# An MLP split into two stages with its features in DRAM, and both products by seven products instead of eight

**Trace summary.** How to read it: one execution, slowest core, us unless ns; L and a number is a source line. 1 busy time by engine, 2 the same in 40 slices (tenths; PEclk the granted TensorE clock), 3 DMA queues, 4 the chain that set the end, 5 groups by cost and what they waited for, 6 DMA issues and landing times.

```text
span 1319.4 us, 20407 instructions
## 1 busy us (share of the span) xinstructions
PE 1304.3 (99%) x7495; PEld 1207.0 (91%) x7495; DVE 699.8 (53%) x1076; ACT 570.7 (43%) x1068; POOL 450.3 (34%) x541
## 2 busy tenths in 40 slices
PE   8999999999999999999999999999999999999998
PEld 6999989999999998889988998999899989998986
DVE  6478842222222236557566566656665666566257
ACT  6355534111111144336445544654455446445433
POOL 4002682000000001004466456645754575467010
PEclk9999999999999999999999999999999999999999
DMA  8211001110111125321110111011101110110152
GB/s 255 100 34 33 22 28 38 49 48 33 48 49 48 41 70 177 128 106 39 64 64 0 64 64 64 0 64 64 55 9 64 64 35 28 64 64 32 65 183 104
DMA packets 23638, 84.42 MB, mean 64 GB/s; under 512 B 3202, under 2 KB 3282, under 8 KB 23562
## 3 DMA queue, kind: packets, MB, share of 16 engines
q1 hardware_dynamic: 17968, 64.30, 14.1%
q0 software_dynamic: 5472, 19.12, 4.5%
q10 hardware_dynamic: 146, 0.27, 0.1%
HBM read 74.38 MB, written 10.39 MB: 64 GB/s over the span
## 4 chain that ended last, share of the span: by engine, by line
PE 94%; DVE 3%; ACT 2%; DMA 1%; issue 1%; SPq 0%; DVEq 0%; ACTq 0%
PE ps L1930 20%; PE ps L1553 19%; PE ps L1554 19%; PE ps L1555 19%; PE ps L1803 9%; PE ps L1574 2%; PE ps L1963 2%; DVE pr L1181 1%; PE ps L1811 1%; ACT pr L783 1%; DMA xrow<-in_x_prompt 1%; PE ps L1777 1%; PE ps L1720 0%; DVE pr L1219 0%; DVE pr L1214 0%
## 5 line engine op out<-in xcount | busy, mean ns | idle before, releaser
L1553 PE MATMUL ps<-xn,wr 128*128 128x384 f32 (+1 forms) x1360 | 447.6, 329 | 0.0
L1554 PE MATMUL ps<-xn,wr 128*128 128x384 f32 (+1 forms) x1360 | 445.4, 327 | 0.0
L1555 PE MATMUL ps<-xn,wr 128*128 128x384 f32 (+1 forms) x1360 | 445.3, 327 | 0.0
L1553 PEld LDWEIGHTS ps<-xn,wr 128*128 128x128 f32 x1360 | 256.4, 188 | 1.0
L1554 PEld LDWEIGHTS ps<-xn,wr 128*128 128x128 f32 x1360 | 256.4, 189 | 0.6
L1555 PEld LDWEIGHTS ps<-xn,wr 128*128 128x128 f32 x1360 | 256.2, 188 | 0.0
L633 POOL TENSOR_TENSOR acc<-acc,tmp 128x512 f32<-128x512 f32 x160 | 239.5, 1519 | 46.6 <-ACT tmp L959 44.7
L1405 DVE TENSOR_TENSOR acc<-acc,ps 128x512 f32<-128x512 f32 x216 | 143.3, 684 | 37.8 <-PE ps L1930 31.3
L959 ACT ACTIVATE tmp<-ps 128x512 f32<-128x512 f32 x168 | 97.2, 597 | 150.8 <-PE ps L1930 120.3
L1930 PE MATMUL ps<-wdh,wfh 128*128 128x512 f32 x392 | 130.3, 390 | 0.0
L1930 PE MATMUL ps<-wdl,wfh 128*128 128x512 f32 x392 | 130.1, 390 | 0.0
(11 more groups left out here) (292 smaller groups left out, 1848.6 us busy)
## 6 DMA issues: line engine op xcount, KB each, us to landing
raw<-in_weights SPq DMA_DIRECT2D x78, 512.0 KB, 3.8
wdf<-in_weights SPq DMA_DIRECT2D x28, 512.0 KB, 4.1
xrow<-in_x_prompt SPq DMA_DIRECT2D x8, 512.0 KB, 8.7
xr<-in_x_prompt POOLq DMA_DIRECT2D x8, 512.0 KB, 5.7
residual_rows<-h POOLq DMA_DIRECT2D x8, 512.0 KB, 3.0
hb<-residual_rows POOLq DMA_DIRECT2D x8, 512.0 KB, 10.8
out_y_prompt<-hb SPq DMA_DIRECT2D x7, 512.0 KB, 2.6
g<-in_vectors POOLq DMA_DIRECT2D x3, 512.0 KB, 4.8
```

The costliest lines, as they stand in the source:

```text
L1553: pe.matmul(out, wh, rh, start=(i == 0), stop=False)
L1554: pe.matmul(out, wh, rl, start=False, stop=False)
L1555: mm = pe.matmul(out, wl, rh, start=False, stop=(i == last))
```

**Starting point.**

| | before |
|---|---|
| median time | 1320.04 us |
| span of the profiled execution | 1319.4 us |
| TensorE matmul busy | 1304.3 us (99%), 7495 instructions |
| TensorE weight load busy | 1207.0 us (91%) |
| VectorE / ScalarE / GpSimd busy | 699.8 / 570.7 / 450.3 us |
| share of TensorE in the chain that ended last | 94% |
| GpSimd add of 128x512 into `acc` | 1519 ns each, 160 of them |
| DMA | 84.42 MB, mean 64 GB/s |

**Computes.**

```python
def finish_layer(x, attn_o, pool_z, ga, gp, w_attn_up, w_pool_up, w_out,
                 g_post_mix, g_pre_mlp, g_post_mlp, w_mlp_up, w_mlp_down):
    ...
    h = x + rms_norm(m @ w_out, g_post_mix)
    f = jnp.square(jax.nn.relu(rms_norm(h, g_pre_mlp) @ w_mlp_up)) @ w_mlp_down
    return h + rms_norm(f, g_post_mlp)
```

**Modification.** The MLP becomes two stages. Stage one computes all 32 feature tiles, in 16 pairs, by the seven products: a weight pair is a 2x2 block (four k tiles by one feature tile each), and the 1,088 rows are halved into 2 x 544, which go through as two matmuls of 272 columns for each weight tile. Row sums S1 to S4 are made once, weight sums T1 to T4 for each pair by GpSimd. The squared features go to DRAM. For the first three pairs products 1 and 2 are run ahead of the rest. Stage two reads the features back in 8 blocks of four feature tiles; each of the seven products sums two tiles in PSUM (six matmuls of 512 columns) before it is added to `acc`. Its weight sums are VectorE's and its feature sums GpSimd's. The last block runs row tile by row tile.

```diff
+HALF = ROWS // 2
+QC = HALF // 2
+N_PAIR = DFF // P // 2
+N_DOWN = DFF // P // 4
+AHEAD = 3
...
+            def product_natmul(number, bank, k, part, source, early, first, last):
+
+                for c in range(2):
+                    mm = pe.matmul(ps[:, bank + c, 0:QC], up_weight(number, k, early)[part],
+                                   up_source(number, k)[source][:, c * QC:(c + 1) * QC], start=first, stop=last,
+                                   skip_group_check=True)
+                return mm
+
+            def up_product(number, bank):
+                for k in range(4):
+                    product_natmul(number, bank, k, 0, 0, None, k == 0 and number not in (2, 3), False)
+                    product_natmul(number, bank, k, 0, 1, None, False, False)
+                    mm = product_natmul(number, bank, k, 1, 0, None, False, k == 3)
+                mm.then_inc(product_n[number], 1)
...
+            pe.wait_ge(n2_hi, 6)
+            pe.wait_ge(e_free, 7)
+            up_early(0, 1, 0)
+            n_turn(7)
+            pe.wait_ge(e_free, 8)
+            up_early(1, 1, 2)
+            pe.wait_ge(u_copy, 1)
+            up_early(0, 2, 0)
+            n_turn(8)
+            pe.wait_ge(u_copy, 2)
+            up_early(1, 2, 2)
+            pe.wait_ge(e_free, 9)
+            up_early(2, 1, 4)
+            pe.wait_ge(u_copy, 3)
+            up_early(2, 2, 4)
...
+            def down_product(number, i):
+
+                s, t = TERMS[number]
+                bank = (DB if number in (5, 3, 2) else DA)[i]
+                for kt in range(2):
+                    sh, sl_ = sl[s][:, 0, kt, i * P:(i + 1) * P], sl[s][:, 1, kt, i * P:(i + 1) * P]
+                    th, tl = sl[t][:, 0, kt, :], sl[t][:, 1, kt, :]
+                    pe.matmul(ps[:, bank, :], sh, th, start=kt == 0 and number in (1, 5, 2), stop=False, skip_group_check=True)
+                    pe.matmul(ps[:, bank, :], sh, tl, start=False, stop=False, skip_group_check=True)
+                    mm = pe.matmul(ps[:, bank, :], sl_, th, start=False, stop=kt == 1, skip_group_check=True)
+                mm.then_inc(product_n[number], 1)
```

The order of VectorE in a down block (`down_low` subtracts 1,024 columns for a low part, `weight_sum` is a sum of 1,024 columns, `right_add` adds 512 columns of PSUM to `acc`):

```diff
+            with dve.Fori(1, LAST) as b:
+                down_low(b, "T4")
+                down_low(b, "A22")
+                sample_add(b)
+                down_low(b + 1, "B11")
+                down_low(b + 1, "A11")
+                down_low(b + 1, "B12")
+                down_low(b + 1, "smp")
+                for i in range(4):
+                    right_add(b, 5, i)
+                weight_sum(b + 1, "T1")
+                for i in range(4):
+                    right_add(b, 6, i)
+                weight_sum(b + 1, "T2")
+                down_low(b + 1, "T1")
+                down_low(b + 1, "S1")
+                for i in range(4):
+                    right_add(b, 3, i)
+                down_low(b + 1, "B22")
+                weight_sum(b + 1, "T4")
+                down_low(b + 1, "S2")
+                down_low(b + 1, "T2")
+                for i in range(4):
+                    right_add(b, 7, i)
+                down_low(b + 1, "S4")
+                down_low(b + 1, "B21")
+                weight_sum(b + 1, "T3")
+                down_low(b + 1, "T3")
+                down_low(b + 1, "S3")
+                down_low(b + 1, "A12")
```

More of the change, by code:

```diff
@@ L463, in _, with up_unit, first_half @@
[L463 to L471, removed]
+            def up_unit(n, s):
+                sp.dma_start(raw[:, s, :], I["weights"][n + U_M]).then_inc(raw_in[s], 16)
+            def first_half(w):
+                sp.wait_ge(ut_sum, w * 4 + 8)
+                if not isinstance(w, int) or w + 2 >= AHEAD:
+                    sp.wait_ge(w_lo, w + 2 + U_M)
+                up_unit(w * 2 + 4, 0)
@@ new lines, in _ @@
+            up_unit(3, 1)
+            for w in range(AHEAD):
+                first_half(w)
+                hidden_out(w, "c22")
+                hidden_out(w, "c21")
+                second_half(w)
+                hidden_out(w, "c12")
+            for w in range(AHEAD, N_PAIR - 2):
+                first_half(w)
+                hidden_out(w, "c11")
+                hidden_out(w, "c22")
+                hidden_out(w, "c21")
+                second_half(w)
+                hidden_out(w, "c12")
@@ new lines, in _, with hidden_sum @@
+            pool.wait_ge(n_r, RT)
+            for w in range(AHEAD):
+                up_sums(w)
+            with pool.Fori(AHEAD, N_PAIR) as w:
+                up_sums(w)
+            def hidden_sum(n, item):
+                place = sf[item][:, :, :]
+                if isinstance(n, int) and n == 0:
+                    pool.wait_ge(product_n[3], N_PAIR)
+                else:
+                    pool.wait_ge(product_n[{"S1": 5, "S2": 6, "S4": 3, "S3": 7}[item]], n * 4 + N_PAIR)
+                if item == "S1":
+                    pool.wait_ge(f0_in, n * 16 + 16)
+                    pool.wait_ge(f1_in, n * 16 + 16)
+                    one = pool.tensor_tensor(place, down_raw("A21"), down_raw("A22"), ALU.add)
+                elif item == "S2":
+                    pool.wait_ge(s_sum, n * 4 + 1)
+                    one = pool.tensor_tensor(place, sf["S1"][:, :, :], down_raw("A11"), ALU.subtract)
+                elif item == "S4":
+                    pool.wait_ge(s_sum, n * 4 + 2)
+                    one = pool.tensor_tensor(place, down_raw("A12"), sf["S2"][:, :, :], ALU.subtract)
+                else:
+                    one = pool.tensor_tensor(place, down_raw("A11"), down_raw("A21"), ALU.subtract)
+                one.then_inc(s_sum, 1)
@@ L661, in _ @@
+            down_pool(0, True)
+            with pool.Fori(1, LAST) as b:
+                down_pool(b)
+            for i in range(3):
+                for x, number in enumerate((1, 2, 4)):
+                    left_add(LAST, number, i, 3 * i + x, False)
             pool.wait_ge(moved_out, 16 * 3)
@@ L887, in _ @@
+                one.then_inc(n2_hi, 1)
             for e in range(2, KD):
                 split(U_E + e)
-            split(U_M)
             act.wait_ge(m_lo, 2 * NC_)
@@ new lines, in _ @@
+            sums_high(E_S3, xf[:, 0:4, HALF:], n2_lo, RT)
+            m1_copy(2, 4, 2)
+            sums_high(E_S2, xf[:, 0:4, 0:HALF], xs_sum, 1)
+            hidden11(2, 4, 0)
+            t14_high(0)
+            sums_high(E_S1, xf[:, 4:8, HALF:], n2_lo, RT)
+            b22_high(0)
+            sums_high(E_S4, xf[:, 4:8, 0:HALF], xs_sum, 2)
+            for w in range(AHEAD):
+                if w + 1 == AHEAD:
+                    b1_high(w + 1)
+                t23_high(w + 1)
+                hidden(w, "C22")
+                t14_high(w + 1)
+                hidden(w, "C21")
+                b22_high(w + 1)
+                hidden(w, "C12")
@@ new lines, in _, with y_root @@
+            down_highs(0)
+            with act.Fori(1, LAST) as b:
+                down_high(b, "T4")
+                down_high(b, "A22")
+                for i in range(4):
+                    down_copy(b, 1, i, i)
+                down_highs(b)
+            def y_root(m):
+                r = Y_SEQ[m]
+                q = lanes(r)
+                if r == RT - 1:
+                    act.wait_ge(y_fold, 1)
+                    act.activation(two(ysq[q, :]), ps[q, 6:8, :], ACT.Square, accum_out=rstat[q, 0, r:r + 1]).then_inc(y_sq, 1)
+                else:
+                    i = r % 4
+                    act.wait_ge(d_add[3 if r < 4 else 7], 4 * LAST + i + 1)
+                    if i < 3:
+                        act.wait_ge(d_pool, N_COPY * LAST + 3 * i + (2 if r < 4 else 3))
+                    else:
+                        act.wait_ge(d_direct, 2)
@@ new lines, in _ @@
+            t14_low(0)
+            sums_low(E_S1, 4, HALF, 3)
+            up_add(0, "U3")
+            b22_low(0)
+            sums_low(E_S4, 4, 0, 4)
+            for w in range(AHEAD):
+                if w:
+                    up_add(w, "U2", w)
+                    up_add(w, "U3")
+                if w + 1 == AHEAD:
+                    b1_low(w + 1)
+                t23_low(w + 1)
+                up_add(w, "C22")
+                up_add(w, "C21")
+                t14_low(w + 1)
+                up_add(w, "C12")
+                b22_low(w + 1)
@@ new lines, in _ @@
+            down_low(0, "T2")
+            for name in f_out:
+                dve.wait_ge(f_out[name], 16 if name == "c11b" else 16 * (N_PAIR - 1) if name == "c11" else 16 * N_PAIR)
+            sample_add(0, True)
+            down_low(0, "S2")
+            for i in range(4):
+                right_add(0, 5, i, True)
+            down_low(0, "S4")
+            for i in range(4):
+                right_add(0, 6, i, True)
+            weight_sum(0, "T3")
+            down_low(0, "T3")
+            down_low(0, "S3")
@@ new lines, in _ @@
+            for i in range(4):
+                right_add(0, 3, i)
+            down_low(0, "A12")
+            for i in range(4):
+                right_add(0, 7, i)
```

(85 more changed lines are left out.)

1453 lines of the change are left out of this document (797 added, 656 removed).

**Effect.** Run time went up by 5.7%.

The kernel after takes 1394.94 us (1391.69 to 1398.66 in four runs) against 1320.3 us: a ratio of 1.0568, with an interval of 1.0549 to 1.0586. The change makes it 74.6 us slower.

What follows compares the result with a forecast made beforehand. TensorE, running one matmul after another, was taken to bound the kernel: 1320 us, less 44 us saved, plus 21 us given back (5 us passage, 16 us waits and first block), made 1297 us; likeliest 1296 us, range 1280 to 1314.

Steps and rivals of the forecast that it cites:

- 44 us of matmul time saved: Both MLP products on TensorE: 38.7 us less in the first and 5.4 us less in the second.
- 21 us given back: 5 us at the turn from out projection to MLP, 16 us for in-order waits and the first down block.
- Pace of short matmuls: TensorE in both products: about 12.5 ns plus 0.418 ns a column, 0.126 us for 272 columns, 0.227 us for 512.
- The price of VectorE's work in a down block: Down blocks: 16 adds of 0.684 us, a sample add, 19 passes at 1.15 or 1.66 us; 34 to 44 us.
- In-order waits and the first block at 16 us in all: Down blocks: in-order waits, plus a first block whose splits can't all be made ahead, add 16 us together.
- The passage into the MLP at 5 us: Out projection to MLP: rows differenced and split before product 6, six early products (18 us) as cover; 5 us lost.
- The strongest way to slower: VectorE paces every down block at contended price plus waits, some 47 us; transitions stall 10 us: 1328 us; chance slower 0.06.
- the 1276 us of the matmul count alone: Whole kernel: the 1320 us before less the 44 us of matmul time saved, with nothing given back.

**Why the prediction was wrong.**

It said 1296 us, 44 us of matmul time saved and 21 us given back. The saving came, a little larger (47 us). What was given back was about 122 us, and the sign turned.

The main cause: in the second product TensorE waited 67.6 us for copies and adds out of PSUM and for splits that the other engines finished late. They were late because each engine runs its instructions in order, behind work that waits for another engine, and because GpSimd's instructions held up VectorE's passes. With both changed, TensorE had hardly an idle moment in the looped blocks: they took 41.9 us each instead of 49.0, and the kernel 1339 instead of 1395 us (most of the sums that GpSimd adds are left out there).

- **Pace of short matmuls: right.** From the last matmuls of the kernel before it took 0.126 us for 272 columns and 0.227 us for 512. The first product ran at 0.125 us; the second, once nothing held the others up, at 41.9 us a block against 41.7 us.
- **The price of VectorE's work in a down block: right on the mean.** A pass of 1,024 columns was put at 1.15 us, or 1.66 us beside GpSimd, and VectorE at 34 to 44 us a block against TensorE's 41.7 us. The 98 passes of the looped blocks took 1.68 us each and VectorE 41.5 us a block. What the mean hid is where the long ones fall. A VectorE instruction with two SBUF inputs stood still while a sum or an add of GpSimd ran, and took from 1.21 to 3.42 us. In one block such hold-ups put 6.8 us on the way to the weight sum T3, behind which ScalarE's copies of product 4 stood, and TensorE stalled 4.38 us for these copies.
- **In-order waits and the first block at 16 us in all: the step that failed.** The sum let two engines that need nearly the same time a block, TensorE 41.7 and VectorE 41.5 us as measured, overlap almost wholly. From the end of the first product to the end, 102 us went over the second's 334 us of matmuls, 67.6 us of them waits. 26.5 us came at one place: TensorE waited for ScalarE's copies, these stood in ScalarE's queue behind parts of the next block, and those waited for features whose load had to wait for the first block's last split. In each looped block came the stall of 4.38 us and about 2.4 us of slower matmuls behind it.
- **What made the waits so long.** Held-up passes are about one half of it in the down blocks. Cutting GpSimd's adds to 8 columns, all else alike, took the kernel from 1395 to 1367 us and a block from 49.0 to 45.0 us. Moving GpSimd's four feature sums to VectorE, more work for it, made the kernel 12.5 us faster; giving four of VectorE's weight sums to GpSimd gained nothing; and cutting 16 of VectorE's PSUM adds in a block gained 4 us, no more than runs of one kernel differ. Order is about the other half. With GpSimd nearly still and the feature sums on VectorE, the changes of order took the kernel from 1360 to 1339 us; with GpSimd out of the blocks altogether, but VectorE's adds of products 2 and 4 behind all its sums for the next block, a block took 51.0 us, and 46.0 us in a better order. A better order while GpSimd worked as before brought nothing: with the copies ahead the kernel took 1403 us, with the first block reordered 1403 us. ScalarE's copies waited for GpSimd itself too, but only 4.0 us in five blocks.
- **The passage into the MLP at 5 us: mis-sized.** It cost 27 us, 20 us of stalls and some 7 us of half clock. The six early products did not cover the row sums' chain through VectorE and the weight sums' chain, where one buffer was loaded three times before GpSimd could begin. A change of order alone gained nothing; with the weights in a buffer of their own as well, the second product began 10 us sooner.
- **No term for the clock.** Behind each of the five stalls of 4.38 us the granted clock fell to 1.2 GHz for a while (a tenth of the time from 1038 to 1283 us). With the stall filled by idle matmuls, every other block kept the full clock and took 46.9 us, the ones between took 54 to 55 us, and the kernel 1403 us. What the half clock costs of its own was not settled.
- **The strongest way to slower**, VectorE pacing every block at the contended price plus its waits, some 47 us, was named with 1328 us and a chance of 0.06. It came nearest to what happened: 49.0 us a block, VectorE 41.5 us busy and 7.5 us waiting. Its total was too low, since the passages cost many times the 10 us that it gave them (27 us into the MLP and some 40 us at the first block), and its chance was far too small, for the estimate itself had VectorE's bounds on both sides of TensorE's 41.7 us.

The shares of order and exclusion do not add up: with GpSimd's adds short and the sums on VectorE, the changes of order gave 20.7 us (1359.8 to 1339.1 us); with the adds whole they gave 8.0 us (1382.5 to 1374.5 us). Why the same blocks ran at 49.0 us in one kernel and at 51.4 us in another that differs only ahead of them was not traced. Nor is it shown where all of the 63 us go by which even the 1339 us kernel is over the 1276 us of the matmul count alone.

**What to carry to other kernels.**

When a change takes work off an engine that was busy 99% of the time, price the helpers of the new stage block by block and not over the span: VectorE was busy 56% of the span but 85% of the down blocks. A group's mean gives the amount of work (1.66 us forecast, 1.68 measured), but not when the one piece is done that another engine waits for. So follow the chain from the wait that must not come late back through the queues, with the longest pass where engines exclude each other, and do not take two engines with nearly equal work to overlap for nothing. Of two engines that exclude each other, give the work to the one that does it in less time (1.14 us against 2.4 us here). Put the operation that frees a PSUM bank ahead of any that waits for another engine, and do not drop such a fix because it gains nothing alone.

**What the runs showed of the hardware that was not expected.**

A VectorE pass of 1,024 float32 columns with both inputs in SBUF took 1.22 us with GpSimd still, 2.31 us beside a train of GpSimd's 512-column adds, and 3.00 us behind the start of a 1,024-column sum of GpSimd, while instructions with an input in PSUM kept their 0.68 and 1.22 us. GpSimd's adds took 1.26 us alone (four in 5.05 us) and 1.6 to 2.0 us beside VectorE's passes. The Trainium skill, page "SBUF — State Buffer", section "SBUF: two separate sides", says that the shared pair is an exclusive lock that whichever starts first holds for the whole instruction; the trace agrees: the pass of 3.00 us began 0.48 us behind the start of a GpSimd sum of 2.40 us and ended 1.1 us behind that sum's end.

The same five down blocks took 49.0 us each in the kernel after and 51.4 us where only the first block was changed: stalls, clock and queues settle into one of several rhythms, worth some 12 us of the total, so such experiments are better read by block than by total.
